# Fewer constants among the first loads, row transposes ahead of the last modulation step, and a gate projection in four column groups

## The edit

The first load of `CST` takes five of its nineteen matrices; the other fourteen are loaded by GpSimd's queue after the first modulation row, before the two gain vectors. The tables `IOTA` (with its columns moved, and 32 columns added) and the masks are loaded after the tokens and count towards `x_loaded`, which rises to 64. TensorE waits for that ahead of the last modulation step, and there transposes the context rows and four of the eight latent blocks. The products of the gate projection go to four column groups by `k % 4`, those of the first half each as soon as its block of `HT` is there; the four partial sums are added by a product with `STACK`, a 128x32 matrix of ones at `p % 32`, which takes the place of the transposes. A `memset` of `zero16` moves from GpSimd's start into VectorE's routing.

```diff
-            pool.memset(zero16, 0.0).then_inc(pool_const, 1)
-            pool.wait_ge(x_loaded, 32)
+            pool.wait_ge(x_loaded, 64)
             pool.wait_ge(unit_done, unit_no[("mod", 0, 0)] + 1)
...
+            pool.dma_start(CST[:, FIRST_CONST:N_CONST, :], ins["consts"][:, FIRST_CONST:N_CONST, :]).then_inc(gain_loaded, 16)
...
-            act.dma_start(CST[:, :, :], ins["consts"]).then_inc(const_loaded, 16)
+            act.dma_start(CST[:, 0:FIRST_CONST, :], ins["consts"][:, 0:FIRST_CONST, :]).then_inc(const_loaded, 16)
...
-            act.dma_start(IOTA, ins["iotas"]).then_inc(const_loaded, 16)
-            act.dma_start(mask_in, ins["masks"]).then_inc(const_loaded, 16)
             act.dma_start(X[:, 0, :], ins["x_prompt"][0]).then_inc(x_loaded, 16)
             act.dma_start(X[:, 1:TILES, :], ins["x_sample"][0].rearrange("(t p) n -> p t n", p=P)).then_inc(x_loaded, 16)
+            act.dma_start(IOTA, ins["iotas"]).then_inc(x_loaded, 16)
+            act.dma_start(mask_in, ins["masks"]).then_inc(x_loaded, 16)
...
-                act.activation(GATEST[:, 320 * h:320 * h + 320], b[0:32, 0:320], ACT.Copy).then_inc(unit_out, 1)
+                act.activation(GATEST[:, 320 * h:320 * h + 320], b[:, 0:320], ACT.Copy).then_inc(unit_out, 1)
...
+                done(dve.memset(zero16, 0.0))
                 done(dve.tensor_tensor_scan(OVC, OV, zero16, 0.0, ALU.add, ALU.add))
...
-            pe.wait_ge(const_loaded, 96)
+            pe.wait_ge(const_loaded, 64)
...
-            for j in range(PIECES):
-                mod_piece(0, 0, j)
-            mod_columns(0)
-            pe.wait_ge(x_loaded, 32)
-            transposes_of_x(0, 0)
-            for k in range(KT):
+            def later_rows(k):
+
                 b = begin(("hTlat", k))
                 for t in range(1, TILES):
                     i = pe.transpose(b[:, (t - 1) * P:t * P], X[:, t, k * P:(k + 1) * P], ident)
-                i.then_inc(unit_done, 1)
-            out_of(("hTlat", KT - 1))
+                return i
+
+            for j in range(PIECES - 1):
+                mod_piece(0, 0, j)
+            pe.wait_ge(x_loaded, 64)
+            ahead = 4
+            for g in range(2):
+                row_transposes(0, 0, g)
+            for k in range(ahead):
+                later_rows(k)
+            mod_piece(0, 0, PIECES - 1)
+            mod_columns(0, 1 + 2 + ahead)
+            for k in range(ahead, KT):
+                later_rows(k).then_inc(unit_done, 1)
 
             w, s = weights(("in", "gates"))
             for h in range(2):
                 b = begin(("gatesT", h))
                 for k in range(KT):
-                    i = pe.matmul(b[0:32, 0:320], w[:, k, :], HT[:, k, 320 * h:320 * h + 320],
-                                  start=(k == 0), stop=(k == KT - 1))
+                    g = k % 4
+                    if h == 0:
+                        out_of(("hTlat", k))
+                    i = pe.matmul(b[32 * g:32 * g + 32, 0:320], w[:, k, :], HT[:, k, 320 * h:320 * h + 320],
+                                  start=(k < 4), stop=(k >= 4))
                 i.then_inc(unit_done, 1)
             b = begin(("gates",))
             out_of(("gatesT", 1))
             for t in range(TILES):
-                i = pe.transpose(b[:, 32 * t:32 * t + 32], GATEST[:, t * P:(t + 1) * P], CST[0:32, C_ID, 0:32])
+                i = pe.matmul(b[:, 32 * t:32 * t + 32], GATEST[:, t * P:(t + 1) * P], STACK, start=True, stop=True)
             i.then_inc(unit_done, 1)
```

More of the change, by code:

```diff
@@ L39 @@
 N_CONST = 19
+FIRST_CONST = 5
 def constants():
@@ L66, in iotas @@
 def iotas():
[L69 to L77, removed]
+    m = np.zeros((P, 73), np.float32)
+    p = np.arange(P)
+    m[:, 0:ETILES] = np.arange(ETILES)
+    m[:, 25:29] = P * np.arange(1, TILES)
+    m[:, 29] = p
+    m[:, 30:40] = p[:, None] + P * np.arange(2 * TILES) - 2 * T
+    m[:, 40] = 2 * T + p
+    m[:, 41:73] = p[:, None] % 32 == np.arange(32)
     return m
@@ L304, in build @@
         GAIN = SLOTS[:, 1, 4608:5632].rearrange("p (g c) -> p g c", g=2)
-        GATEST = Z[0:32, 7680:7680 + T]
+        GATEST = Z[:, 7680:7680 + T]
         SG = [SLOTS[:, 0, 4608:5120], SLOTS[:, 1, 5632:6144]]
@@ L449, in build @@
         HOTL = routing(2 * TILES * P).rearrange("p (n i) -> p n i", n=2 * TILES)
-        zero16 = small(16)
+        zero16 = routing(16)
         big = routing(2 * TILES * ETILES)
@@ L466, in build @@
         assert ht[0] <= 5120
-        IOTA = small(66)
+        IOTA = small(73)
+        STACK = IOTA[:, 41:73]
         tokgate = small(2)
@@ L914, in _ @@
                         pool.wait_ge(unit_out, unit_no[("tm", "va", TILES - 1)] + 1)
-                        pool.wait_ge(pool_const, 8)
+                        pool.wait_ge(pool_const, 7)
                     if s:
@@ L924, in _ @@
             pool.tensor_tensor(rstd, st20, half, ALU.pow).then_inc(rstd_ready, 1)
-            pool.wait_ge(gain_loaded, 32)
+            pool.wait_ge(gain_loaded, 48)
             for t in range(TILES):
@@ L1541, in _ @@
             tt, ts, stt = dve.tensor_tensor, dve.tensor_scalar, dve.scalar_tensor_tensor
-            dve.wait_ge(const_loaded, 96)
+            dve.wait_ge(x_loaded, 64)
             done(dve.tensor_copy(MB[:, :, :], mask_in), masks_ready)
@@ L1547, in _ @@
             dve.wait_ge(small_loaded, 64)
-            dve.wait_ge(pool_const, 8)
+            dve.wait_ge(pool_const, 7)
             for d in range(2):
@@ L1673, in _ @@
             dve.wait_ge(rstd_ready, 1)
-            dve.wait_ge(gain_loaded, 32)
+            dve.wait_ge(gain_loaded, 48)
             gated(YA, 0)
@@ L1933, in dve_moe @@
                 b4 = big[:, 0:64].rearrange("p (e j) -> p e j", e=16)
-                done(tt(b4, CNT.unsqueeze(2).to_broadcast([P, 16, 4]), IOTA[:, 9:13].unsqueeze(1).to_broadcast([P, 16, 4]),
+                done(tt(b4, CNT.unsqueeze(2).to_broadcast([P, 16, 4]), IOTA[:, 25:29].unsqueeze(1).to_broadcast([P, 16, 4]),
                         ALU.is_gt))
                 done(dve.tensor_reduce(OV, b4, AX.X, ALU.add))
+                done(dve.memset(zero16, 0.0))
                 done(dve.tensor_tensor_scan(OVC, OV, zero16, 0.0, ALU.add, ALU.add))
@@ L1940, in dve_moe @@
                 done(ts(OBASE, OBASE, float(P), float(P * (NEXP - 1) - 1), ALU.mult, ALU.add))
-                done(ts(EBASE, IOTA[:, 16:32], float(P), -1.0, ALU.mult, ALU.add))
+                done(ts(EBASE, IOTA[:, 0:16], float(P), -1.0, ALU.mult, ALU.add))
                 done(tt(OBASE, OBASE, EBASE, ALU.subtract))
@@ L1954, in dve_moe @@
                 nt = 2 * TILES
-                tiles_ = IOTA[:, 16:16 + ETILES].unsqueeze(1).to_broadcast([P, nt, ETILES])
+                tiles_ = IOTA[:, 0:ETILES].unsqueeze(1).to_broadcast([P, nt, ETILES])
                 bt = big.rearrange("p (n i) -> p n i", n=nt)
@@ L1961, in dve_moe @@
                 done(stt(low, tile_at_slot, -float(P), slotf, ALU.mult, ALU.add))
-                done(tt(TOKV, IOTA[:, 53:63], low, ALU.subtract))
+                done(tt(TOKV, IOTA[:, 30:40], low, ALU.subtract))
                 hot, weighted = HOTT[:, :, 0:ETILES], HOTT[:, :, ETILES:2 * ETILES]
@@ L1972, in dve_moe @@
                 done(tt(bo, OVC.unsqueeze(1).to_broadcast([P, ETILES - NEXP, 16]),
-                        IOTA[:, 16:16 + ETILES - NEXP].unsqueeze(2).to_broadcast([P, ETILES - NEXP, 16]), ALU.is_le))
+                        IOTA[:, 0:ETILES - NEXP].unsqueeze(2).to_broadcast([P, ETILES - NEXP, 16]), ALU.is_le))
                 done(dve.tensor_reduce(eotf[:, NEXP:ETILES], bo, AX.X, ALU.add))
                 done(ts(eotf[:, NEXP:ETILES], eotf[:, NEXP:ETILES], float(NEXP - 1), None, ALU.min))
-                done(dve.tensor_copy(eotf[:, 0:NEXP], IOTA[:, 16:32]))
+                done(dve.tensor_copy(eotf[:, 0:NEXP], IOTA[:, 0:16]))
                 done(ts(ngf, OVC[:, 15:16], float(NEXP), None, ALU.add))
@@ L1983, in dve_moe @@
                 dve.tensor_copy(WSLOT, b[:, ETILES:2 * ETILES])
-                done(ts(destf, b[:, 0:ETILES], IOTA[:, 63:64], None, ALU.add))
+                done(ts(destf, b[:, 0:ETILES], IOTA[:, 40:41], None, ALU.add))
                 done(ts(past_rows, destf, T - 0.5, None, ALU.is_ge))
@@ L2195, in mod_piece, with mod_columns @@
                 i.then_inc(unit_done if j == last else mod_done, 1)
-            def mod_columns(l):
+            def mod_columns(l, finished=1):
                 g = GROUPS.index((l, 0))
@@ L2203, in mod_columns @@
                     i = pe.transpose(b[:, q * P:(q + 1) * P], MSUM[:, g % 2, q * P:(q + 1) * P], ident)
-                i.then_inc(unit_done, 1)
+                i.then_inc(unit_done, finished)
             def fill(stage, step):
@@ L2211, in fill, with row_transposes @@
                         mod_piece(*item[1:])
+            def row_transposes(l, t, g):
+                b = begin(("hT", l, t, g))
+                for q in range(4):
```

(7 more changed lines are left out.)

## What the kernel has to compute

```python
def _modulation(cvec, w, b):
    m = jax.nn.silu(cvec) @ w + b
    return tuple(t[:, None, :] for t in jnp.split(m, 6, axis=-1))

def _even_mixer(h, w_in, gate_b, ...):
    qa, ka, va, oa, ga, qkv_b, zb, bb, ab = _split(h @ w_in, EVEN_SPLIT_WIDTHS)
    ...                      # mLSTM heads (qa, ka, va, oa, ga), gated delta heads (the rest)
    y = jnp.concatenate([_merge(ya), _merge(yb)], axis=-1).astype(h.dtype) @ w_out
    return y, states
...
# each layer: h = x * (1 + scale) + shift, mixer (mLSTM and delta, or attention),
# residual and layer norm, then a mixture of 16 experts, residual and layer norm
```

## The kernel as it stood

| what | us |
|---|---|
| time, median of 3 runs (1707.34 to 1710.92) | 1710.21 |
| the profiled execution's own time | 1714.09 |
| its span | 1712.2 |
| TensorE busy with products | 1491.3 (87%) |
| first instruction of TensorE | 20.94 |
| last step of the first modulation row begins | 40.87 |
| gate projection begins | 54.74 |
| `qa` begins | 66.23 |

### Its profile

How to read it: one execution, slowest core, us unless ns; L and a number is a source line. 1 busy time by engine, 2 the same in 40 slices (tenths; PEclk the granted TensorE clock), 3 DMA queues, 4 the chain that set the end, 5 groups by cost and what they waited for, 6 DMA issues and landing times. The chain is left out here.

```text
span 1712.2 us, 19371 instructions
## 1 busy us (share of the span) xinstructions
PE 1491.3 (87%) x6919; PEld 897.7 (52%) x6927; DVE 722.2 (42%) x1356; ACT 457.3 (27%) x1012; POOL 305.3 (18%) x458
## 2 busy tenths in 40 slices
PE   3899879999999997985999947998999986999970
PEld 0565564666588884463544413435665453444430
DVE  0101277227545456643432224123654953422327
ACT  0311210134354541121222213105664020222211
POOL 1100010000253432001433211000000002433210
PEclk8999999999999998986999968998999987999995
DMA  9342202341100013363899745545003063999844
GB/s 324 109 147 99 99 1 62 121 128 50 49 2 14 1 50 148 147 261 130 315 366 369 288 184 194 197 166 130 1 2 144 4 234 110 351 363 366 298 191 184
DMA packets 108240, 273.90 MB, mean 160 GB/s; under 512 B 19377, under 2 KB 21637, under 8 KB 101885
## 3 DMA queue, kind: packets, MB, share of 16 engines
q1 hardware_dynamic: 90956, 211.67, 34.9%
q0 software_dynamic: 15952, 56.93, 9.1%
q10 hardware_dynamic: 1248, 4.19, 0.7%
HBM read 244.65 MB, written 28.12 MB: 159 GB/s over the span
## 5 line engine op out<-in xcount | busy, mean ns | idle before, releaser
L2634 PE MATMUL PS<-SLOTS,Z 128*128 128x512 f32 x576 | 258.4, 602 | 4.2 <-ACT Z L1409 4.2
L2634 PEld LDWEIGHTS PS<-SLOTS,Z 128*128 128x128 f32 x576 | 108.8, 193 | 131.1 <-issue 131.1
L2226 PE MATMUL PS<-HT,SLOTS 128*128 128x320 f32 x640 | 174.9, 434 | 0.0
L2226 PEld LDWEIGHTS PS<-HT,SLOTS 128*128 128x128 f32 x640 | 120.9, 190 | 54.9 <-issue 5.7
L2653 PE MATMUL PS<-SLOTS,Z 128*128 128x512 f32 x288 | 133.1, 606 | 8.0 <-DVE Z L2014 8.0
L1016 POOL TENSOR_TENSOR SMALL<-SMALL 128x1 f32<-128x1 f32 x142 | 59.2, 417 | 292.1 <-DVE Z L2023 162.2
L2240 PE MATMUL PS<-SLOTS,HT 128*128 128x512 f32 x240 | 105.9, 601 | 1.8 <-DVE Z L1635 1.1
L2704 PE MATMUL PS<-SLOTS,HT 128*128 128x512 f32 x240 | 107.1, 603 | 0.0
L2023 DVE TENSOR_TENSOR Z<-Z 128x1024 f32<-128x1024 f32 x36 | 44.1, 1226 | 139.6 <-ACT Z L1424 131.3
L2010 DVE TENSOR_TENSOR Z<-Z,PS 128x256 f32<-128x256 f32 x36 | 15.2, 421 | 171.7 <-ACT Z L1415 171.7
L2653 PEld LDWEIGHTS PS<-SLOTS,Z 128*128 128x128 f32 x288 | 53.3, 195 | 62.7 <-issue 55.8
(11 more groups left out here) (413 smaller groups left out, 2334.8 us busy)
## 6 DMA issues: line engine op xcount, KB each, us to landing
SLOTS<-in_w_mod SPq DMA_DIRECT2D x23, 2048.0 KB
SLOTS<-in_w_gate SPq DMA_DIRECT2D x36, 1024.0 KB
SLOTS<-in_w_up SPq DMA_DIRECT2D x36, 1024.0 KB
SLOTS<-in_w_down SPq DMA_DIRECT2D x36, 1024.0 KB
SLOTS<-in_w_in_even SPq DMA_DIRECT2D x8, 2048.0 KB
Z<-expert_rows SPq DMA_DIRECT2D x20, 512.0 KB, 9.8
SLOTS<-in_w_qkv_odd SPq DMA_DIRECT2D x3, 2048.0 KB
h_rows<-Z POOLq DMA_DIRECT2D x10, 512.0 KB, 10.8
```

Source lines behind the costliest of these rows:

```text
L2226: i = pe.matmul(b[:, 0:320], w[:, k, m * P:(m + 1) * P], HT[:, k, 320 * h:320 * h + 320], start=(k == 0), stop=(k == KT - 1))
L2634: x = pe.matmul(PS[:, 2 + u, :].rearrange("p (m c) -> p m c", m=2), XGT[:, u, k, :], w[:, :, k, :], start=(k == 0), stop=(k == KT - 1))
```

## Measured

The kernel now needs 0.7% less time.

The changed kernel takes 1700.84 us (median of 8 runs, 1695.6 to 1708.94), the kernel before 1711.95 us beside it: 11.1 us less, a ratio of 0.993 with an interval of 0.9911 to 0.995. The profiled execution took 1702.46 us, with a span of 1700.6 us.

A forecast was written before the change was run, and what follows sets the result against it. The prediction took one chain in the first 66 us as the bound, with TensorE mostly awaited later; bytes 2.2, transposes 0.5 and gates 8.3, less 0.5, gave 10.5 us saved: 1699.5 us, range 1694 to 1706.5.

The forecast's parts named there:

- All terms lie on one chain: First 66 us, up to `qa`: loads, last modulation step, filling of `HT` and gate projection follow one another; savings should reach the end.
- The gates shrink: Gate projection before `qa`: four column groups, first half hidden behind ScalarE, leave about 2 of 10.49 us, gaining 8 to 8.5.
- Moving 0.92 MB of constants: Loads before the last modulation step: the chain waits for bytes, so moving fourteen of nineteen matrices frees about 2.2 us.
- The transposes ahead: Before the last modulation step: 24 transposes fit mostly into its wait, saving about 0.3 us, perhaps 1 more at higher clock.
- Up to 2 us are lost: Start of `qa`: a low clock there would cost up to 2 us against the gains.
- The feared way to a slower kernel: Sparse products lower the clock through `qa`, adding 26 us against 11 saved: 1725 us; slower by over 0.2% had chance 0.04.
- Two new instructions in the routing: Routing: the two instructions added there cost some tenths of a us.
- the clock and the routing: Deduction of 0.5 us in the forecast sum, set against possible low clock at `qa` and two new routing instructions.

## Review

### Why the prediction was right

The forecast was 1699.5 us, with a range of 1694 to 1706.5 and a saving of 10.5 us; measured were 1700.84 us and a saving of 11.1 us. The main cause of the gain is the gate projection: with that part of the change alone the kernel took 1701.91 us against 1709.3, a ratio of 0.9959 (0.9935 to 0.9983), and the time from the last modulated block to the next projection (`qa`) fell from 11.54 to 3.58 us, 7.96 us. With everything but the gate projection the ratio was 0.9972 (0.9956 to 0.9988).

- *All terms lie on one chain in the first 66 us, and what is saved there reaches the end.* This held as far as the runs can tell. The next projection began 12.9 us earlier in the profiled pair (one profile of each kernel), and the medians of the totals differ by 11.1 us, with an interval of 8.6 to 15.2 us (0.0050 and 0.0089 of 1711.95). Whether a microsecond or two is lost on the way can't be told, since the time from that projection to the end varied by 11 us between the profiles of eight kernels whose work there is nearly the same.
- *The gates shrink from 10.49 us to about 2 us, a gain of 8 to 8.5 us.* The products end 1.85 us after the last block of the modulated input is ready. The gain is 7.96 us because adding the four partial sums takes longer than the transposes it replaces (ten records in 1.27 us against five in 0.46). The prediction did not have this term. About 1.9 us of the gain are the clock's: 32 records at the high clock's 0.27 us are 8.6 us, and before the change they took 10.49, with a granted clock of 0.66 from 55 to 60 us. The two halves of the edit overlap: beginning each product as soon as its block is there, in one group of partitions, brings the 11.54 us to 6.09; four groups without the early start bring them to 6.39; both together to 3.58. The products in column groups ran at four times the pace of those in one group: at a granted clock of 0.50 four records in 0.53 us against one.
- *Moving 0.92 MB of constants behind the first modulation row frees 2.2 us.* The right mechanism and nearly the right size. In the profiled pair the last modulation step began 3.00 us earlier, but landings differ by up to 1.5 us between executions, so several kernels say more. With all nineteen matrices in the first load the last modulation step began at 39.37 to 40.87 us in three kernels, with five at 37.06 to 37.87 us in five kernels, 2.6 us apart in the mean. With only the load of all nineteen matrices put back, and the small tables still behind the tokens, it began at 39.58 us, with the later group.
- *The transposes ahead save about 0.3 us, perhaps 1 us more by the clock.* Mis-sized: 0.5 us went into the sum, and taking this part out cost 1.56 us from the start of the last modulation step to the next projection. About 0.2 us of this are the transposes' own, as forecast; the rest, which the forecast called possible and hardly counted, is the clock's. TensorE does transposes right before that step, so the step runs at a granted clock of 1.00 in 1.92 us; without them it idles for 3.6 us first, and the step takes 3.28 us at 0.63. The time of the transposes was hidden behind ScalarE either way, as predicted.
- *Up to 2 us are lost at the start of the next projection if the clock is low then.* This did not come. With the early products, one every 0.67 us behind ScalarE, the granted clock was 1.00 from 45 to 50 us, and the next projection began at 0.28 us a record. The feared way to a slower kernel, a low clock through that projection, had it the wrong way round: in the kernel before, the clock fell in the gate products after the idle wait of 4.48 us.
- *Two new instructions in the routing cost some tenths.* In the changed kernel's trace VectorE is busy for 0.07 us with each; what they cost the total was not measured.

So the sum had one term too small (the transposes, by about 1 us), one too small by some tenths (the bytes), a cost that hardly arose (0.5 us for the clock and the routing) and one that had been left out (0.7 us for adding the partial sums, within the 7.96). The terms as measured are 2.6 + 1.56 + 7.96, about 12.1 us in sum, and not 10.5. The interval of 8.6 to 15.2 us holds both sums. The mechanism was right; that 10.5 came within 1 us of the measured 11.1 is partly luck.

### What to carry to other kernels

When an engine waits for another that delivers block by block, start the dependent products block by block: it hides their time, here TensorE's granted clock also stayed at 1.00, and it alone gave two thirds of the largest gain (5.45 of 7.96 us) without any packing into column groups. Filling a wait with work that would have been hidden anyway can still pay, by the clock of what comes next. A change at the start of a kernel is best judged in the trace at the first point where the old and the new program coincide; a single total varied here by as much as the change was worth.

### What the runs showed of the hardware that was not expected

- Nearly the same list of loads landed 1.5 us apart in two executions (the last step began at 39.37 and at 40.87 us, with loads that differ by 3.5 KB), although the rate was 390 to 430 GB/s in most slices of both.
- After a wait of 4.58 us without a product TensorE ran at the lower of its two clock levels: in the kernel with four groups and no early start the granted clock was 0.50 (1.2 of 2.4 GHz) from 49 to 54 us, and the 32 records took 4.50 us. With a product every 0.67 us ahead of that stretch it was 1.00 from 45 to 54 us.
- Column groups ran fully side by side: at a granted clock of 0.50 four records of 320 columns took the 0.53 us that one takes in one group. The Trainium skill, "TensorEngine Tiling (Array Packing)", section "Theoretical Speedup", gives up to a factor of 4 where a small dimension is at most 32; here, with 32 output columns, the trace agrees: 0.53 us for four records against 0.53 for one.
